# The second gate round of a dense expert layer, split into two halves of 32 first keys and spread among the expert blocks

## The chip, the cores and the metric

One core of a Trainium2 chip runs the whole program. The metric is the device time of one execution in microseconds (us), the median over runs; lower is better.

## The reference, cut to what matters

The layer is a token mixer followed by a product-key retrieval over 128 x 128 = 16,384 single-neuron experts. Only the second part is touched here. Each of the 512 tokens has 8 heads, and each head chooses 16 experts by a pair of keys (first key i, second key j, expert 128 i + j) with a softmax gate:

```python
out = sum over 8 heads, 16 choices of  gate * gelu(x . u_tab[expert]) * v_tab[expert]
```

with rows of 1024 values in `u_tab` and `v_tab`, 64 MB each.

## The kernel before, in words

**Two ways to do the same thing.** Tokens 0 to 255 (two tiles of 128) are done by gathering: the POOL engine (GpSimd) fetches the chosen rows by indirect DMA, 256 "rows" in all, where a row is one 128 x 1024 f32 tile (0.524 MB) of U and one of V. DVE (VectorE) multiplies and reduces a U tile with the token tile (`product_row`, line 1004), and 32 rows later adds the V tile, weighted (`add_row`, line 1025). A ring of 6 tiles holds each table, so POOL fetches row n + 6 only when DVE is done with row n. Tokens 256 to 511 (DENSE = 256) are done densely: all of U and V pass through PE (TensorE), which needs the gate of every (token, expert) pair as a matrix.

**The dense part is two rounds of 64 first keys**, r = 0 and r = 1. A block is the 128 experts of one first key. In each round:

- U phase: 32 jobs `("act", r, k)` of two blocks each, PE line 1173. PE writes gelu inputs into a PSUM bank.
- V phase: 64 jobs `("expert", r, i)`, PE line 1226, which multiply the weighted activations `X[:, i, :]` with V block i and add into four PSUM banks that stay put until the end.
- Gate round: 32 jobs `("gate", r, n)`, groups of 8 tokens, PE line 1386: 16 products of 64 columns each. Their operands are one-hot matrices that DVE builds from the chosen keys: `first_key` (line 1038), the second keys `ohj` (line 1049), and `ohi` = first-key one-hots times gate pieces (line 1050), then a drain that releases PE (`s_oh`, line 1055). Two buffers of each.

SP (SyncE) loads U and V blocks in pairs of 1.05 MB into a ring of 4 pairs (line 474), each when PE is done with the pair four before it.

**The order.** PE, ACT and DVE each follow a fixed order. PE and ACT walk one list, made by `static_jobs`; the list is: round-0 U phase, gate round 0, round-0 V phase, gate round 1, round-1 U phase, round-1 V phase. In round 0 the gate round follows the U phase, and DVE multiplies gates into X (`dense_weights`, line 1074). In round 1 the gates come first: ACT (ScalarE) copies each gate bank into X (line 659), and when PE has filled an "act" bank, ACT applies gelu in place (line 656, `s_gl`), and DVE multiplies it with X (`gated_gelu`, line 1084) and frees the bank. Jobs use four banks in turn.

DVE walks a loop over n = 0 to 287 (line 1127). Each pass does `product_row(n)` if n < 256 and `add_row(n - 32)` if n >= 32. Other work is hung on values of n, ahead of the row: one `choose_gathered` (top-k and index work of a head) at n = 2, 18, ..., 210; gate round 0 at n = 80; gate round 1 at n = 140, all 32 groups in one go; `gated_gelu(k)` at n = 141 + 15k // 8, so k = 0 to 31 spread over rows 141 to 199; the layer norm of the first finished tile (`finish`) after row 160; `dense_scale`, which needs PE's end, after row 272. ACT's list also holds the `gelu` jobs of the gathered units (16 rows each).

Of the kernel before, what the change touches and what calls it, by code (L numbers as in the profile page):

```python
# [5 lines left out]
P = 128  # L6
# [5 lines left out]
PH, TOPK, NK = 8, 16, 128  # L12
# [5 lines left out]
DENSE = (NT - GATHERED) * P  # L18
# [46 lines left out]
def static_jobs():  # L65
# [92 lines left out]

    during = {(0, 2): 0, (0, 9): 1, (0, 20): 2, (0, 28): 3, (1, 6): 8, (1, 15): 9, (1, 23): 10, (1, 31): 11}

    def dense_first_half(r):
        for n in range(HALF // 2):
            add("act", r, n, by="act" if r == 0 else "dve")
            if (r, n) in during:
                jobs.append(("gelu", (during[r, n],), None))
            if (r, n) == (0, 24):
                jobs.append(("gates", (), None))
            if (r, n) == (0, 29):
                add("selT", 0, by="act")
                add("selT", 1, by="act")  # L170

    def gate_round(r):
        for n in range(GROUPS):
            add("gate", r, n, by="dve" if r == 0 else "act")
# [42 lines left out]
def layer(nc, x, w_in, sgu_ln_w, sgu_ln_b, sgu_w_s, sgu_b, decay_fwd, decay_bwd, gn_w, w_out, ln1_w, ln1_b,  # L217
# [9 lines left out]
    JOBS, USED, FRONT = static_jobs()  # L227
    BANK = {(kind,) + arg: (b, n) for kind, arg, _, b, n in JOBS}

    ctx = ExitStack()  # L230
    with ctx:
# [31 lines left out]
        def w_full(g):  # L263
# [43 lines left out]
        dring = [y[:, 2048:4096], big[:, 6 * D:8 * D], big[:, 14 * D:16 * D], xT1[:, 0:2048]]  # L307
        ohj = wr[:, :].bitcast(f16).rearrange("p (b q n t) -> p b q n t", b=2, q=2, t=4)
        lookd = wr[:, :].bitcast(bf16)
# [4 lines left out]
        lookg = work[:, 0:256].bitcast(bf16)  # L314
        alpha_ident = ohi[:].rearrange("p b q c n t -> p (b q c n t)")[:, 0:2 * P].bitcast(f32)
        eqi = [work[:, 256 * k:256 * k + 256].bitcast(f16).rearrange("p (q n t) -> p q n t", q=2, t=4)
               for k in range(2)]
# [22 lines left out]
        wgt = sb("wgt", [P, 2, TOPK])  # L340
        sel = sb("sel", [P, 2, 2, PH, TOPK])
        gated = sb("gated", [P, 2 * PH, TOPK])
        dsum = sb("dsum", [P, 2 * PH])
# [41 lines left out]
        s_gates, s_selT = sem("gates_ready"), sem("selT_ready")  # L385
        s_oh = sem("onehots_ready")
        s_act, s_wgtd = sem("dense_gelu_ready"), sem("dense_weights_ready")
# [159 lines left out]
        def _(act):  # L547
# [13 lines left out]
            for kind, arg, by, b, n in JOBS:  # L561
# [93 lines left out]
                elif kind == "act":  # L655
                    A.activation(bank, bank, ACT.Gelu).then_inc(s_gl, 1)
                elif kind == "gate":
                    n_ = arg[1]
                    A.activation(X[:, :, 8 * n_:8 * n_ + 8], bank.rearrange("p (t i) -> p i t", t=8), ACT.Copy,
                                 scale=1.0 / GATE_SCALE).then_inc(free[b], 1)  # L660
                    if n_ == GROUPS - 1:
                        A.drain().then_inc(s_gx, 1)
                elif kind == "selT":
                    a = arg[0]
                    copy(selT[:, 0:2, a * P:(a + 1) * P], bank4[:, 0:2, :])
                    copy(gateT[0][:, a * P:(a + 1) * P], bank4[:, 2, :]).then_inc(free[b], 1)
                    A.drain().then_inc(s_selT, 1)
# [25 lines left out]
        def _(dve):  # L693
# [341 lines left out]

            def first_key(r, n):

                V.tensor_tensor(eqi[n % 2], spread(0, n, HALF), both(grid[:, r * HALF:(r + 1) * HALF, :], HALF),
                                ALU.is_equal)

            def gate_rows(r, n):

                g = r * GROUPS + n
                if n + 1 < GROUPS:
                    first_key(r, n + 1)
                if r == 1 and n >= 2:
                    b, used_ = BANK["gate", r, n - 2]
                    dve.wait_ge(full[b], used_ + 1)
                V.tensor_tensor(ohj[:, g % 2], spread(1, n, NK), both(grid[:], NK), ALU.is_equal)  # L1049
                V.tensor_tensor(ohi[:, g % 2].rearrange("p q c n t -> p q c (n t)"),  # L1050
                                eqi[n % 2].rearrange("p q n t -> p q (n t)").unsqueeze(2).broadcast_to(
                                    [P, 2, PIECES, HALF * 4]),
                                pieces[:, 2 * n:2 * n + 2].rearrange("p q c t -> p (q c) t").unsqueeze(2).broadcast_to(
                                    [P, 2 * PIECES, HALF, 4]), ALU.mult)
                fence().then_inc(s_oh, 1)  # L1055

            def gate_pieces():
# [10 lines left out]
            def dense_weights(n):  # L1068
                b, used_ = BANK["gate", 0, n]
                dve.wait_ge(full[b], used_ + 1)  # L1070
# [56 lines left out]
            for n in range(ROWS + LAG):  # L1127
# [7 lines left out]
                if n == 67:  # L1135
                    dense_gates()
                for r in range(2):
                    if n == ROUND_ROW[0] and r == 0:
                        dve.wait_ge(s_selT, 2)
                        gate_pieces()  # L1140
                    if n == ROUND_ROW[r]:
                        first_key(r, 0)
                        fence()
                        for g in range(GROUPS):
                            gate_rows(r, g)
                            if g and r == 0:
                                dense_weights(g - 1)
                        if r == 0:
                            dense_weights(GROUPS - 1)
                            fence().then_inc(s_wgtd, 1)  # L1150
                for k in products_after(n):
# [16 lines left out]
        def _(pe):  # L1168
# [44 lines left out]
            for kind, arg, by, b, n in JOBS:  # L1213
# [166 lines left out]
                elif kind == "gate":  # L1380
                    r, n_ = arg
                    g = r * GROUPS + n_
                    pe.wait_ge(s_oh, g + 1)
                    for t in range(8):
                        for c in range(PIECES):
                            last = T.matmul(bank[:, t * HALF:(t + 1) * HALF], ohj[:, g % 2, t // 4, :, t % 4],  # L1386
                                            ohi[:, g % 2, t // 4, c, :, t % 4],
                                            start=(c == 0), stop=(c == PIECES - 1))
                last.then_inc(full[b], 1)
                if kind == "query0" or (kind == "query" and arg[1] == 1):  # L1390
# [44 lines left out]
```

## Time and profile before

| what | us |
|---|---|
| median of 3 runs (lowest, highest) | 1541.63 (1539.1, 1546.96) |
| the profiled execution, its own time | 1545.35 |
| its span in the profile | 1543.3 |
| PE busy (share of the span) | 1352.5 (88%) |
| DVE busy | 1174.4 (76%) |
| POOL busy | 658.3 (43%) |
| ACT busy | 203.1 (13%) |
| DMA | 444.15 MB, mean 288 GB/s |

The span is the stretch from the first to the last instruction that the profiler recorded; the execution's own time has 2.05 us around it. Busy shares are means over stages with different limits. The stages here, by what PE does, are: round-0 U phase to 658, gate round 0 to 731.7, round-0 V phase to 962.7, gate round 1 to 1023.7, round-1 U phase to 1245.6, round-1 V phase to 1465.5, and after that the last gathered rows on DVE and the output.

### The profile page before, as it was taken

The numbers are of one execution on the slowest core, as the hardware profiler recorded it, in microseconds if no ns is written. First come the engines' busy times: TensorE is split into PE (matmuls) and PEld (weight loads), VectorE is DVE, ScalarE is ACT, GpSimd is POOL, SyncE is SP. The second block draws the span as 40 slices with busy tenths as digits, with TensorE's granted clock in tenths as the row PEclk, the third lists the DMA queues.
The fourth block names the chain that finished last, engine by engine and source line by source line (L and its number), as shares of the span: only waits on it lengthen the run. The fifth ranks groups of instructions, "written<-read, shape, count | busy, mean of one in ns | idle before, by whom it ended". The sixth has DMA issues, their size and how long they took to land.

```text
span 1543.3 us, 17009 instructions
## 1 busy us (share of the span) xinstructions
PE 1352.5 (88%) x5906; PEld 950.0 (62%) x5906; DVE 1174.4 (76%) x2515; ACT 203.1 (13%) x320; POOL 658.3 (43%) x548
## 2 busy tenths in 40 slices
PE   8999989999999997655989999589999999999900
PEld 6787754788888886544434444578888854444400
DVE  5736336778888898589986867968898786765788
ACT  4233010211201011110000000221011010000010
POOL 2243101141434355400556555015566756566672
PEclk9999999999999997755989999579999999999955
DMA  6311423366888899900899999429999999999995
GB/s 230 138 56 55 183 64 119 105 221 228 323 340 338 322 354 379 380 28 1 304 412 413 414 413 414 161 93 349 414 393 414 413 414 413 413 414 413 412 352 211
DMA packets 118276, 444.15 MB, mean 288 GB/s; under 512 B 11568, under 2 KB 24368, under 8 KB 101808
## 3 DMA queue, kind: packets, MB, share of 16 engines
q0 software_dynamic: 73728, 268.47, 45.1%
q1 hardware_dynamic: 43888, 173.56, 29.0%
q8 instruction: 47, 0.77, 0.2%
q10 hardware_dynamic: 576, 1.05, 0.2%
q14 instruction: 37, 0.30, 0.1%
HBM read 440.93 MB, written 2.10 MB: 287 GB/s over the span
## 4 chain that ended last, share of the span: by engine, by line
PE 40%; DVE 21%; DMA 20%; POOL 7%; issue 6%; DVEq 4%; ACT 1%; another core or an unknown queue 1%; SPq 0%; ACTq 0%
PE ps L1173 28%; DMA big<-in_peer_v_dram,idx 17%; PE ps L1190 7%; DVE y L1025 5%; POOL big L535 4%; DVE big L1004 3%; POOL big L525 3%; DMA big<-in_peer_u_dram,idx 3%; DVE ohi L1050 2%; DVEq L1055 2%; DVE pool_mem L1074 1%; DVE wr L1049 1%; PE ps L1332 1%; PE ps L1313 1%; PE ps L1359 1%
## 5 line engine op out<-in xcount | busy, mean ns | idle before, releaser
L525 POOL DMA_INDIRECT big<-in_peer_u_dram,idx x256 | 296.2, 1157 | 605.5 <-DVE dots L1004 478.4
L1025 DVE SCALAR_TENSOR_TENSOR y<-big,wgt,y 128x1024 f32<-128x1024 f32 x256 | 328.3, 1282 | 57.0 <-DMA big<-in_peer_v_dram,idx 42.6
L1004 DVE CUSTOM_DVE_ANT_0 big<-big,xh 128x1024 f32<-128x1024 f32 x256 | 311.7, 1224 | 72.2 <-DMA big<-in_peer_u_dram,idx 43.1
L535 POOL DMA_INDIRECT big<-in_peer_v_dram,idx x256 | 301.1, 1176 | 118.0 <-issue 70.0
L1173 PE MATMUL ps<-xT,big 128*128 128x256 f32 x1024 | 230.1, 384 | 12.4 <-issue 12.3
L1173 PEld LDWEIGHTS ps<-xT,big 128*128 128x128 f32 x1024 | 197.5, 193 | 42.3 <-issue 15.1
L1226 PE MATMUL ps<-big,pool_mem 128*128 128x512 f32 x512 | 222.3, 592 | 0.0
L1226 PEld LDWEIGHTS ps<-big,pool_mem 128*128 128x128 f32 x512 | 97.3, 190 | 122.5 <-issue 122.5
L1386 PE MATMUL ps<-ohi,wr 128*128 128x64 f16 x1024 | 73.6, 241 | 60.1 <-DVEq L1055 60.1
L1226 PE MATMUL ps<-xT,pool_mem 128*128 128x512 f32 x256 | 116.6, 605 | 5.1 <-issue 5.1
L1226 PE MATMUL ps<-y,pool_mem 128*128 128x512 f32 x256 | 114.3, 600 | 0.8 <-DVEq L1150 0.8
L1173 PE MATMUL ps<-xT,y 128*128 128x256 f32 x512 | 114.0, 381 | 0.0
L1173 PE MATMUL ps<-xT 128*128 128x256 f32 x512 | 113.1, 379 | 0.0
L1386 PEld LDWEIGHTS ps<-ohi,wr 128*128 128x128 f16 x1024 | 64.6, 124 | 69.8 <-issue 69.7
L1173 PEld LDWEIGHTS ps<-xT,y 128*128 128x128 f32 x512 | 97.7, 191 | 13.3
L1173 PEld LDWEIGHTS ps<-xT 128*128 128x128 f32 x512 | 97.3, 190 | 13.2
L1173 PE MATMUL ps<-xT,pool_mem 128*128 128x256 f32 (+1 forms) x512 | 101.5, 357 | 1.8 <-ACTq L623 1.5
L1173 PEld LDWEIGHTS ps<-xT,pool_mem 128*128 128x128 f32 x512 | 87.3, 193 | 12.0 <-issue 2.4
L1226 PEld LDWEIGHTS ps<-xT,pool_mem 128*128 128x128 f32 x256 | 49.5, 193 | 69.6 <-issue 69.6
L1226 PEld LDWEIGHTS ps<-y,pool_mem 128*128 128x128 f32 x256 | 49.2, 193 | 62.4 <-issue 61.4
L403 POOL TENSOR_TENSOR weight_parts<-big,weight_parts 128x1024 fp32r<-128x1024 f32 x20 | 49.0, 2473 | 85.6 <-ACT weight_parts L551 85.5
L1190 PE MATMUL ps<-weight_parts,x_hi 128*128 128x512 f32 x320 | 82.9, 404 | 0.8 <-ACT weight_parts L551 0.8
(214 smaller groups left out, 1260.6 us busy)
## 6 DMA issues: line engine op xcount, KB each, us to landing
big<-u_pairs_dram SPq DMA_DIRECT2D x32, 1024.0 KB
big<-v_pairs_dram SPq DMA_DIRECT2D x32, 1024.0 KB
y<-u_pairs_dram SPq DMA_DIRECT2D x16, 1024.0 KB
xT<-u_pairs_dram SPq DMA_DIRECT2D x16, 1024.0 KB
y<-v_pairs_dram SPq DMA_DIRECT2D x16, 1024.0 KB
xT<-v_pairs_dram SPq DMA_DIRECT2D x16, 1024.0 KB
big<-in_w_in_dram SPq DMA_DIRECT2D x24, 512.0 KB, 5.7
pool_mem<-in_peer_w_q_dram SPq DMA_DIRECT2D x12, 1024.0 KB, 7.5
```

The costliest lines, as they stand in the source:

```text
L403: return engine.tensor_tensor(w_lo(g)[:, ks, :], w_full(g)[:, ks, :], w_hi(g)[:, ks, :].bitcast(f32), ALU.subtract)
L525: nc.gpsimd.indirect_dma_start(urow[n % RING], None, peer_u2, bass.IndirectOffsetOnAxis(ap=idx[:, u, e:e + 1], axis=0)).then_inc(s_u[n % R ...
L535: nc.gpsimd.indirect_dma_start(vrow[n % RING], None, peer_v2, bass.IndirectOffsetOnAxis(ap=idx[:, u, e:e + 1], axis=0)).then_inc(s_v[n % R ...
L1004: V.tensor_tensor_reduce(out=urow[n % RING], in0=urow[n % RING], in1=xh[:, u // PH * D:(u // PH + 1) * D], scale=1.0, scalar=0.0, op0=ALU. ...
L1025: V.scalar_tensor_tensor(acc_rows[t], vrow[n % RING], wgt[:, u % 2, e:e + 1], acc_rows[t], ALU.mult, ALU.add).then_inc(s_vadd, 1)
L1049: V.tensor_tensor(ohj[:, g % 2], spread(1, n, NK), both(grid[:], NK), ALU.is_equal)
L1050: V.tensor_tensor(ohi[:, g % 2].rearrange("p q c n t -> p q c (n t)"), eqi[n % 2].rearrange("p q n t -> p q (n t)").unsqueeze(2).broadcast_to(
L1055: fence().then_inc(s_oh, 1)
L1173: last = T.matmul(dst, lhs(i), rhs(i), start=(i == 0), stop=(i == n - 1))
L1190: last = T.matmul(dst, *((a, b_) if x_left else (b_, a)), start=(n == 0 and k == 0), stop=(n == 2 and k == KC - 1))
L1226: last = T.matmul(acc[a][:, half * 512:(half + 1) * 512], X[:, i, a * P:(a + 1) * P], rows_v[:, half * 512:(half + 1) * 512], start=False, ...
L1386: last = T.matmul(bank[:, t * HALF:(t + 1) * HALF], ohj[:, g % 2, t // 4, :, t % 4], ohi[:, g % 2, t // 4, c, :, t % 4], start=(c == 0), s ...
```

## The change

Gate round 1 is no longer one block of work. It becomes 32 "team" jobs `("team", 1, s, m)`: half s (first keys 64 + 32 s onwards, 32 of them), m = 0 to 15 for groups of 16 tokens. Each has 32 products of 32 columns. Half 0 stands in the list before V blocks 33, 35, ..., 63 of round 0; half 1 stands before U jobs 0 to 15 of round 1. On DVE, half 0 is hung on rows 111 + 15m // 8 and half 1 on rows 141 + 15m // 8; `gated_gelu(k)` moves to row 142 + 15k // 8. The one-hots of the second keys have three buffers (two in `wr`, one in `sel`), first-key buffers take 16 tokens. Gate round 0 stays as it is. Six gelu jobs of the gathered units change place in the list.

```diff
-ROUND_ROW = (80, 140)
+ROUND_ROW = 80
+QUARTER = HALF // 2
+TEAMS = DENSE // 16
+SPREAD = ((1, 0), (1, 1))
+def team_rows(r, s):
+    first = {(0, 1): ROUND_ROW + 1, (1, 0): ROUND_ROW + 31, (1, 1): ROUND_ROW + 61}[r, s]
+    return [first + m * 15 // 8 for m in range(TEAMS)]
+def teams_after(n):
+    return [(r, s, m) for r, s in SPREAD for m, row in enumerate(team_rows(r, s)) if row == n]
 def products_after(n):
-    return [k for k in range(HALF // 2) if n == ROUND_ROW[1] + 1 + k * 15 // 8]
+    return [k for k in range(HALF // 2) if n == ROUND_ROW + 62 + k * 15 // 8]
...
-    during = {(0, 2): 0, (0, 9): 1, (0, 20): 2, (0, 28): 3, (1, 6): 8, (1, 15): 9, (1, 23): 10, (1, 31): 11}
+    during = {(0, 2): 0, (0, 9): 1, (0, 20): 2, (0, 28): 3, (1, 3): 8, (1, 10): 9, (1, 19): 10, (1, 27): 11}
     def dense_first_half(r):
         for n in range(HALF // 2):
+            if r == 1 and n < TEAMS:
+                add("team", 1, 1, n, by="act")
             add("act", r, n, by="act" if r == 0 else "dve")
...
         for n in range(HALF):
+            if r == 0 and n >= QUARTER + 1 and (n - QUARTER) % 2:
+                m = (n - QUARTER) // 2
+                add("team", 1, 0, m, by="act")
+                if m in between:
+                    jobs.append(("gelu", (between[m],), None))
             jobs.append(("expert", (r, n), None))
+    between = {1: 6, 9: 7}
     dense_first_half(0)
-    gate_round(0)
-    dense_second_half(0, range(4, 8))
-    gate_round(1)
+    gate_round()
+    dense_second_half(0, range(4, 6))
     dense_first_half(1)
...
-                elif kind == "gate":
-                    n_ = arg[1]
-                    A.activation(X[:, :, 8 * n_:8 * n_ + 8], bank.rearrange("p (t i) -> p i t", t=8), ACT.Copy,
+                elif kind == "team":
+                    _, s, m = arg
+                    if m == 0:
+                        act.wait_ge(s_vblkd, QUARTER * (s + 1))
+                    A.activation(X[:, QUARTER * s:QUARTER * (s + 1), 16 * m:16 * m + 16],
+                                 bank.rearrange("p (t i) -> p i t", t=16), ACT.Copy,
                                  scale=1.0 / GATE_SCALE).then_inc(free[b], 1)
-                    if n_ == GROUPS - 1:
+                    if m == TEAMS - 1:
                         A.drain().then_inc(s_gx, 1)
...
+            def team_rows_of(r, s, m):
+                g = TEAM0[r, s] + m
+                keys = grid[:, r * HALF + s * QUARTER:r * HALF + (s + 1) * QUARTER, :]
+                V.tensor_tensor(eq16, selT[:, 0, 16 * m:16 * m + 16].rearrange("p (q t) -> p q t", q=4).unsqueeze(
+                    2).broadcast_to([P, 4, QUARTER, 4]), keys.unsqueeze(1).broadcast_to([P, 4, QUARTER, 4]),
+                    ALU.is_equal)
+                fence()
+                if g >= 2:
+                    b, used_ = BANK[TEAM[g - 2]]
+                    dve.wait_ge(full[b], used_ + 1)
+                V.tensor_tensor(ohi16[:, g % 2].rearrange("p q c n t -> p q c (n t)"),
...
+                                    [P, 4 * PIECES, QUARTER, 4]), ALU.mult)
+                for side in range(2):
+                    e = 2 * g + side
+                    if e >= 3 and e % 2:
+                        dve.wait_ge(s_ohd, (e - 3) // 2 + 1)
+                    elif e >= 3:
+                        b, used_ = BANK[TEAM[(e - 3) // 2]]
+                        dve.wait_ge(full[b], used_ + 1)
+                    V.tensor_tensor(ohj3[e % 3], spread(1, 2 * m + side, NK), both(grid[:], NK), ALU.is_equal)
+                    fence().then_inc(s_oh, 1)
...
                 b, _ = BANK["act", 1, n]
-                if n == 0:
-                    dve.wait_ge(s_gx, 1)
+                if n % TEAMS == 0:
+                    dve.wait_ge(s_gx, n // TEAMS + 1)
                 dve.wait_ge(s_gl, n + 1)
...
+                for r, s, m in teams_after(n):
+                    team_rows_of(r, s, m)
                 for k in products_after(n):
                     gated_gelu(k)
...
+                elif kind == "team":
+                    r, s, m = arg
+                    g = TEAM0[r, s] + m
+                    for t in range(16):
+                        e = 2 * g + t // 8
+                        if t % 8 == 0:
+                            pe.wait_ge(s_oh, GROUPS + e + 1)
+                        for c in range(PIECES):
+                            last = T.matmul(bank[:, t * QUARTER:(t + 1) * QUARTER], ohj3[e % 3][:, t // 4 % 2, :, t % 4],
+                                            ohi16[:, g % 2, t // 4, c, :, t % 4],
+                                            start=(c == 0), stop=(c == PIECES - 1))
+                        if t == 7:
+                            last.then_inc(s_ohd, 1)
```

## Rows read from the trace of the kernel before

**Rows 1.** Windows, five stages: busy us of each engine, TensorE clock, DMA share, GB/s.
```profile
731.70:844.40 112.70, 107.61 (x237) 46.64 (x238) 93.15 (x171) 3.18 (x5) 67.57 (x61) 0.94 0.94 370
844.40:962.70 118.30, 118.27 (x276) 52.06 (x274) 86.35 (x162) 3.40 (x6) 64.88 (x58) 1.00 1.02 414
962.70:1023.70 61.00, 36.63 (x512) 32.23 (x513) 55.70 (x100) 18.52 (x31) 3.40 (x3) 0.54 0.29 114
1023.70:1135.10 111.40, 111.40 (x517) 97.98 (x514) 88.46 (x181) 12.51 (x21) 55.82 (x47) 0.99 0.91 353
1135.10:1465.50 330.40, 330.40 (x1025) 194.37 (x1023) 253.77 (x402) 31.96 (x51) 209.88 (x175) 1.00 1.02 412
```

**Rows 2.** Windows of line 1025 (xN counts `add_row`): us, DVE busy, clock, DMA, GB/s.
```profile
731.70:844.40 112.70, 39.73 (x31) 0.94 0.94 370
844.40:1158.20 313.80, 78.22 (x61) 0.91 0.84 333
1158.20:1465.50 307.30, 101.34 (x79) 1.00 1.02 413
1465.50:1493.70 28.20, 20.53 (x16) 0.56 0.95 352
1493.70:1543.30 49.60, 26.97 (x21) 0.50 0.68 243
```

**Rows 3.** Timeline of DVE, end of the second gate round: start us, us, what.
```profile
1019.53 0.42 DVE L1038 TENSOR_TENSOR work<-selT,grid 128x512 f16<-128x512 f16 x1
1019.88 0.69 DVE L1049 TENSOR_TENSOR wr<-selT,grid 128x1024 f16<-128x1024 f16 x1
1020.48 0.68 DVE L1050 TENSOR_TENSOR ohi<-work,pieces 128x1024 f16<-128x1024 f16 x1
1021.28 0.69 DVE L1049 TENSOR_TENSOR wr<-selT,grid 128x1024 f16<-128x1024 f16 x1
1021.89 0.68 DVE L1050 TENSOR_TENSOR ohi<-work,pieces 128x1024 f16<-128x1024 f16 x1
```

**Rows 4.** Timeline of all engines, last gate group and first round-1 U blocks.
```profile
1022.75 1.16 PE L1386 MATMUL ps<-ohi,wr 128*128 128x64 f16 x16 [0.26 <-DVEq L1055]
1023.72 7.94 PE L1173 MATMUL ps<-xT,y 128*128 128x256 f32 x32
1031.50 13.98 PE L1173 MATMUL ps<-xT,big 128*128 128x256 f32 x64
1032.38 0.69 DVE L1084 TENSOR_TENSOR pool_mem<-ps,pool_mem 128x512 f32<-128x512 f32 x1 [7.22 <-ACT ps L656]
1032.99 1.22 DVE L1004 CUSTOM_DVE_ANT_0 big<-big,xh 128x1024 f32<-128x1024 f32 x1
1045.31 7.07 PE L1173 MATMUL ps<-xT 128*128 128x256 f32 x32
```

**Rows 5.** Timeline of DVE around one choose_gathered and one row.
```profile
1052.36 0.29 DVE L884 MAX8 top<-pool_mem 128x8 f32<-128x128 f32 x1
...
1062.01 0.68 DVE L1084 TENSOR_TENSOR pool_mem<-ps,pool_mem 128x512 f32<-128x512 f32 x1
1062.60 1.22 DVE L1004 CUSTOM_DVE_ANT_0 big<-big,xh 128x1024 f32<-128x1024 f32 x1
...
1065.16 1.23 DVE L1004 CUSTOM_DVE_ANT_0 big<-big,xh 128x1024 f32<-128x1024 f32 x1
```

**Rows 6.** Timeline of DVE, the first token tile finished after row 160.
```profile
1109.36 1.29 DVE L730 BATCH_NORM_STATS2 st<-y 128x6 f32<-128x512 f32 x2
...
1116.52 0.69 DVE L1084 TENSOR_TENSOR pool_mem<-ps,pool_mem 128x512 f32<-128x512 f32 x1
```

**Rows 7.** Windows at the restart of PE at 1023.7: busy, clock, DMA, GB/s.
```profile
1023.00:1026.00 3.00, 3.00 (x22) 2.65 (x20) 2.16 (x3) 0.73 (x2) 1.74 (x1) 0.61 0.03 8
1026.00:1029.00 3.00, 3.00 (x16) 2.64 (x15) 0.00 (x0) 0.00 (x0) 0.94 (x1) 1.00 0.71 209
```

**Rows 8.** Timeline of PE, V blocks 32 and 33 of round 0.
```profile
852.64 7.03 PE L1226 MATMUL ps<-y,pool_mem 128*128 128x512 f32 x16
```

More of the change, by code:

```diff
@@ L170, in dense_first_half, with gate_round @@
                 add("selT", 1, by="act")
-    def gate_round(r):
+    def gate_round():
         for n in range(GROUPS):
-            add("gate", r, n, by="dve" if r == 0 else "act")
+            add("gate", n, by="dve")
     def dense_second_half(r, units):
@@ L228, in layer @@
     BANK = {(kind,) + arg: (b, n) for kind, arg, _, b, n in JOBS}
+    TEAM = [("team",) + rs + (m,) for rs in SPREAD for m in range(TEAMS)]
+    TEAM0 = {rs: k * TEAMS for k, rs in enumerate(SPREAD)}
     ctx = ExitStack()
@@ L308, in layer @@
         ohj = wr[:, :].bitcast(f16).rearrange("p (b q n t) -> p b q n t", b=2, q=2, t=4)
+        ohj3 = [ohj[:, 0], ohj[:, 1]]
         lookd = wr[:, :].bitcast(bf16)
@@ L314, in layer @@
         lookg = work[:, 0:256].bitcast(bf16)
+        ohi16 = ohi[:].rearrange("p b q c n t -> p b (q c n t)").rearrange(
+            "p b (q c n t) -> p b q c n t", q=4, c=PIECES, t=4)
         alpha_ident = ohi[:].rearrange("p b q c n t -> p (b q c n t)")[:, 0:2 * P].bitcast(f32)
+        eq16 = work[:, 0:256].bitcast(f16).rearrange("p (q n t) -> p q n t", q=4, t=4)
         eqi = [work[:, 256 * k:256 * k + 256].bitcast(f16).rearrange("p (q n t) -> p q n t", q=2, t=4)
@@ L1034, in spread, with first_key, gate_rows @@
                     [P, 2, width, 4])
[L1036 to L1043, printed above, removed]
-                if n + 1 < GROUPS:
[L1045 to L1050, printed above, removed]
+            def first_key(n):
+                V.tensor_tensor(eqi[n % 2], spread(0, n, HALF), both(grid[:, 0:HALF, :], HALF), ALU.is_equal)
+            def gate_rows(n):
+                if n + 1 < GROUPS:
+                    first_key(n + 1)
+                V.tensor_tensor(ohj[:, n % 2], spread(1, n, NK), both(grid[:], NK), ALU.is_equal)
+                V.tensor_tensor(ohi[:, n % 2].rearrange("p q c n t -> p q c (n t)"),
                                 eqi[n % 2].rearrange("p q n t -> p q (n t)").unsqueeze(2).broadcast_to(
@@ L1068, in dense_weights @@
             def dense_weights(n):
-                b, used_ = BANK["gate", 0, n]
+                b, used_ = BANK["gate", n]
                 dve.wait_ge(full[b], used_ + 1)
@@ L1136, in _ @@
                     dense_gates()
[L1137 to L1150, printed above, removed]
+                if n == ROUND_ROW:
+                    dve.wait_ge(s_selT, 2)
+                    gate_pieces()
+                    first_key(0)
+                    fence()
+                    for g in range(GROUPS):
+                        gate_rows(g)
+                        if g:
+                            dense_weights(g - 1)
+                    dense_weights(GROUPS - 1)
+                    fence().then_inc(s_wgtd, 1)
+                for r, s, m in teams_after(n):
+                    team_rows_of(r, s, m)
                 for k in products_after(n):
@@ L1380, in _ @@
                 elif kind == "gate":
-                    r, n_ = arg
-                    g = r * GROUPS + n_
-                    pe.wait_ge(s_oh, g + 1)
+                    n_ = arg[0]
+                    pe.wait_ge(s_oh, n_ + 1)
                     for t in range(8):
                         for c in range(PIECES):
-                            last = T.matmul(bank[:, t * HALF:(t + 1) * HALF], ohj[:, g % 2, t // 4, :, t % 4],
-                                            ohi[:, g % 2, t // 4, c, :, t % 4],
+                            last = T.matmul(bank[:, t * HALF:(t + 1) * HALF], ohj[:, n_ % 2, t // 4, :, t % 4],
+                                            ohi[:, n_ % 2, t // 4, c, :, t % 4],
                                             start=(c == 0), stop=(c == PIECES - 1))
+                elif kind == "team":
[11 more added lines that the diff above has]
+                            last.then_inc(s_ohd, 1)
                 last.then_inc(full[b], 1)
```

7 lines of the change are left out of this document (6 added, 1 removed).

## The prediction

> **What bounds the kernel now.** I read the windows by stage first, then the count of rows, then the timeline at the seams. From 962.7 to 1023.7 us PE does the second gate round: 61.0 us, 36.6 busy, clock at 0.54, while DMA falls to 114 GB/s; in the stages around it DMA moves 353 to 414 GB/s and PE is never idle [rows 1]. That hole is what the change is aimed at. After it everything is full: PE runs 330.4 us without a gap from 1135.1 to its end at 1465.5, with DMA at 413 GB/s [rows 1]. The counts of line 1025 say where the gathered rows stand. DVE stands at row 80 at 731.7, and each count of `add_row` is a row, so row 111 begins at 844.4 (31 on), row 172 at 1158.2 (61 on), row 251 stands at PE's end (79 on), row 267 at 1493.7 (16 on), and from there it is 49.6 us to the end [rows 2]. So the end is set by the two together: PE must finish, and DMA must have fetched the rows, while POOL can run only 6 rows ahead of DVE.
>
> A second thing to see is how DVE already waits for PE in the round-1 U phase. Its first `gated_gelu` (line 1084) waited 7.22 us for the gelu of the first act job [rows 4]. Before, that costs little, because PE then runs up to four banks ahead.
>
> **Terms, from the rows.**
> - A row of DVE with both tables and no wait: 1062.60 to 1065.16, 2.56 us. A `choose_gathered`: 1052.36 to 1062.01, 9.65 us. A `gated_gelu`: 0.6 us to the row behind it [rows 5]. `finish` of the first tile: 1109.36 to 1116.52, 7.2 us [rows 6].
> - A team on DVE: the operations keep their sizes (512 elements for the first keys, 1024 for `ohi`, 1024 for each `ohj`), but `ohj` comes twice. Successive starts lie 0.35 us after the first-key operation, 0.60 after `ohj`, and 0.80 after `ohi` where a drain stands between, so a drain adds 0.20 [rows 3]. Then 0.55 + 0.60 + 0.80 + 0.80 = 2.75 us. PE starts 0.86 us after the last operation ahead of it starts (1021.89 to 1022.75 [rows 3, 4]), so 0.55 + 0.60 + 0.86 = 2.01 us after the team's start; the second side is ready 0.80 later, under PE's first half.
> - A team on PE: 16 products take 1022.75 to 1023.72, 0.97 us, at the lower of the clock's two levels (0.5, or 1.2 GHz) [rows 4, 7]. A team has 32 of half the columns, with as many weight loads of the same 128 x 128. No row shows 32 columns. If the loads set the pace it is 1.94 us, if the columns and the clock do, 0.97; with stalls perhaps 2.3. I take 1.94, the pace of the nearest row, since the loads are unchanged. The Trainium skill, page "TensorE: Matmul & The Clock Gate", section "LDWEIGHTS (loading the stationary operand)", says that a load's time goes with the columns of the stationary operand; that speaks against the split, and by its 107 ns a load, as an estimate, a team would take 3.4 us. The 61 ns a pair in the row is faster than that, and the row decides.
> - An act job: two take 1031.50 to 1045.31, 6.91 us each. From its end 0.88 us to the start of `gated_gelu` (ACT's gelu between), and 0.61 on to the row [rows 4].
>
> **Part A, V blocks 33 to 63 with 16 teams between.** PE starts block 32 at 852.64, and 32 blocks last to 962.7, 3.44 us each [rows 1, 8]. After block 32 (856.1) come 31 blocks and 16 teams: 106.6 + 31.0 = 137.6 us, to 993.7. DVE needs, from row 111 at 844.4, 30 rows, 16 teams and two choices (rows 114 and 130): 76.8 + 44.0 + 19.3 = 140.1, to 984.5 and 2.0 more for the first one-hots of half 1: close behind, not ahead. DMA has 60 tiles of 0.524 MB and 16 pairs of 1.05 in it, 48 MB in 140 us, 345 GB/s against the 414 it reached there [rows 1], so it no longer sets this stage; for gathers that come late I add 3 us. Part A ends at 996.7. The two-teams guard (`ohi16` has two buffers) never binds before that, and ACT's copies of 0.6 us are hidden under the blocks. SP's pair loads are issued by PE's progress, four pairs deep, and cost nothing; their cover is a PE that is now slower.
>
> **Part B, U jobs 0 to 15 with 16 teams.** This is the step that decides. PE's order is team k, act k, team k+1. DVE's is team k at row 141 + 15k // 8, `gated_gelu(k)` one row later, and team k+1 usually one row after that. `gated_gelu(k)` waits for act k (`s_gl`), and team k+1 stands behind it on DVE; PE can't start act k+1 without team k+1. So the two engines take turns, and the four act banks are of no more use. One turn, from a team's start to the next one's: 2.01 (one-hots) + 1.94 (team) + 6.91 (act) + 0.88 (gelu) + 0.61 (`gated_gelu`) + 2.56 (the row between) = 14.91 us, against 6.91 before.
>
> In each turn PE idles some 6 us. The clock: in the gate round it stood at 0.54 [rows 1], and on the restart it was 0.61 in the first 3 us and 1.00 in the next [rows 7]; the first act job took 7.94 where a later one takes 7.07 [rows 4]. I charge that 0.87 us per turn: 15.78. The Trainium skill, same page, section "HAM oscillation — how this bites in real kernels", has the rule that a kernel with waits between short bursts starts each burst cold. By that rule the 0.87 is paid in each turn; without it in none, and the sum would be 12 us less.
>
> 15k // 8 steps by one from k = 0 to 1 and from 8 to 9: there team k+1 comes before `gated_gelu(k)`, and two jobs go in one turn of 24.63 (15.78 + 1.94 + 6.91). So 12 turns of 15.78 and 2 of 24.63: 238.6 us. On the same path lie the choice at row 146 (9.65) and `finish` after row 160 (7.2); the choice at row 162 stands while PE works, and 2.75 + 2.56 + 9.65 = 14.96 against the 12.6 that PE and ACT need costs 2.3. Sum 257.8. From PE's first team to the end of act 15 the one-hots at the front (2.01) and the row at the back (4.05) drop out: 251.7 us. PE is done with act 15 at 1248.4, where before it was 1135.1 [rows 1]: 113 us late. The gates of the gathered units (`gelu` 6 to 9 in ACT's list) wait for rows that DVE has passed by then; nothing.
>
> **After that** no team is left. PE needs its 330.4 us again: 1578.8. DVE is at row 172 with U tile 178 and V tile 146 next to fetch: 188 tiles and 44 pairs, 98.6 + 46.1 = 144.7 MB. At 413 GB/s DMA moves 136.5 MB by PE's end, which leaves 8 MB, 16 tiles: DVE is at row 266 or 267. From row 267 it took 49.6 us [rows 2]: 1628.4. So part of the 113 us comes back, 28 us, because the rows are 15 further on at PE's end. The span grows by 85 us: 1630 by the profiled execution's own 1545.35, and against the median of 1541.6, from which the profiled one differs by 0.2%, **1627 us**.
>
> **Rivals.**
> - *DVE runs ahead and the turns don't form* (the other side). Speaking for it: the guard lets DVE be two teams ahead, and the hole in DMA goes. Then part B goes by DVE's work: 4.80 (1.875 rows) + 2.75 + 0.6 + 1.7 (choices, finish) = 9.8 a job, 157 us, to 1154; PE ends at 1484, and with the same tail the median is 1532. It decides if `gated_gelu(k)` finds act k done, which needs PE ahead of DVE by a job; the order of the lists forbids it, since team k+1 is behind `gated_gelu(k)`. 0.06, of which a third would not be told from no change: I call 0.5% the least that a measurement of this kernel tells.
> - *PE stays at the low clock all through part B.* 16 act jobs at twice 6.91 add 111 us, less the 12 charged: 1725. For it: 6 us of idleness in each 16. Against: full clock 3 us after the restart [rows 7]. 0.04.
> - *PE halts as in round 0.* From 731.7 to 852.64 there were 32 blocks, 110.1 us by the later pace, so 10.9 were lost [rows 1, 8], only part of them to the clock. The change gives PE 512 more products and loads while DMA is busy; two more such halts make 1649. 0.08.
>
> **The numbers.** My forecast has 0.82. Its own bounds: teams on PE at half price take 15 off part B and let DVE end part A 7 earlier, no clock cost 12: down to 1593. Clock at twice its cost, teams at 2.3 us and part A held by the gathers as before (118 us and 44 of teams) add 12 + 12 + 12: 1663. With the halts inside, 1590 to 1664. Faster 0.04, same 0.02, slower 0.94.
>
> **What would show it.** In the changed profile: act jobs of round 1 in pairs of 6 us idle and 9 us busy from about 997 to 1248, the idleness ended by DVE's drain behind `ohj`; `gated_gelu` 0 to 15 waiting for line 656's gelu; DMA near 200 GB/s there; PE's end 113 us later and the stretch behind it some 50 us. I am wrong if PE runs teams and act jobs back to back, or if part A ends far from 997.

## The result, and the profile after

The changed kernel takes 1641.22 us (median of 8 runs, 1637.11 to 1644.66) against 1542.68 for the kernel before in the same runs: a ratio of 1.064, 95% interval 1.062 to 1.066. That is 98.5 us slower. The forecast was 1627 us, slower, with a range of 1590 to 1664.

The page of the changed kernel, its span and the busy shares of the engines:

```profile
span 1638.5 us, 18132 instructions
PE 1377.5 (84%) x6418; PEld 965.5 (59%) x6418; DVE 1197.3 (73%) x2547; ACT 203.1 (12%) x320; POOL 669.5 (41%) x548
```

PE has 512 more products and is busy 25 us longer, DVE 23 us, but their shares fell from 88% and 76%: of the 95 us that the span grew by, 70 us are added idleness of PE and 72 us added idleness of DVE.

Its windows by stage; the columns are those of [rows 1]: us, then PE, PEld, DVE, ACT and POOL busy with counts, TensorE clock, DMA share, GB/s.

```profile
843.20:989.00 145.80, 130.94 (x762) 65.99 (x760) 132.80 (x239) 15.92 (x26) 75.51 (x63) 0.94 0.94 361
989.00:1239.90 250.90, 155.78 (x1024) 130.62 (x1025) 139.50 (x258) 24.65 (x41) 76.64 (x59) 0.78 0.60 199
1239.90:1290.00 50.10, 50.10 (x234) 44.09 (x233) 39.56 (x80) 7.84 (x13) 24.75 (x21) 1.00 0.91 341
1290.00:1570.40 280.40, 280.32 (x793) 150.28 (x791) 206.09 (x315) 20.93 (x33) 176.25 (x144) 1.00 1.02 412
1239.90:1570.40 330.50, 330.42 (x1025) 194.37 (x1023) 245.65 (x393) 28.77 (x46) 201.00 (x164) 1.00 1.00 401
1570.40:1638.50 68.10, 0.00 (x0) 0.00 (x0) 58.48 (x80) 8.04 (x15) 34.19 (x29) 0.54 0.74 258
```

Read against [rows 1]: the hole of 61.0 us is gone, since PE goes from the last V block (988.2) to the first U job (990.3) almost at once. In its place stands a stretch of 250.9 us in which PE is busy for 155.8, the clock is at 0.78 and DMA moves 199 GB/s. Then come the same 330.5 us without a gap as before, with DMA at 341 GB/s in the first 50 and at 412 from there on, 401 on the mean, and 68.1 us behind PE's end.

The windows of line 1055, which is `add_row` in the changed kernel (line 1025 before), to be read against [rows 2]:

```profile
843.20:1239.90 396.70, 76.86 (x60) 0.84 0.72 258
1239.90:1570.40 330.50, 108.55 (x85) 1.00 1.00 401
1570.40:1638.50 68.10, 42.86 (x34) 0.54 0.74 258
```

85 rows pass in the 330.5 us, and 34 are left at PE's end, where the kernel before had 37.

The timeline of one turn in part B, all engines but for PE's weight loads and POOL (start us, us, engine, line, what; in brackets the idle time before and who ended it). Lines 1223 and 1446 are the U jobs and the teams on PE, 683 is ACT's gelu, 1135 `gated_gelu`, 1034 and 1055 the row, 1086 and 1105 the one-hots:

```profile
1053.17 0.69 PE L1446 MATMUL ps<-ohi,wr 128*128 128x32 f16 x16 [5.75 <-DVEq L1106]
1054.44 8.14 PE L1223 MATMUL ps<-xT,y 128*128 128x256 f32 x32
1062.62 0.58 ACT L683 ACTIVATE ps<-ps 128x512 f32<-128x512 f32 x1 [7.38 <-PE ps L1223]
1063.23 0.69 DVE L1135 TENSOR_TENSOR pool_mem<-ps,pool_mem 128x512 f32<-128x512 f32 x1 [6.84 <-ACT ps L683]
1063.84 1.22 DVE L1034 CUSTOM_DVE_ANT_0 big<-big,xh 128x1024 f32<-128x1024 f32 x1
1066.36 0.43 DVE L1086 TENSOR_TENSOR work<-selT,grid 128x512 f16<-128x512 f16 x1
1067.82 1.49 DVE L1105 TENSOR_TENSOR wr<-selT,grid 128x1024 f16<-128x1024 f16 x2
1068.68 1.43 PE L1446 MATMUL ps<-ohi,wr 128*128 128x32 f16 x32 [6.10 <-DVEq L1106]
```

The U job ends at 1062.6, ACT's gelu follows, `gated_gelu` had waited 6.84 us for it, then DVE does one row (1063.84 to 1066.36), then the one-hots of the next team, and PE, idle for 6.10 us, starts that team at 1068.68. From team to team it is 15.5 us. That is the step named in part B of the prediction: over the whole of part B, `gated_gelu` (line 1135) waited 14 times for ACT's gelu, 93.9 us in all, and PE waited 13 times for DVE's one-hots, 94.6 us in all.

The longest waits of PE for DVE there stand where other work lies in the turn: the choice at row 146, the layer norm after row 160, the choice at row 162 (timeline of PE):

```profile
1011.28 1.44 PE L1446 MATMUL ps<-ohi,wr 128*128 128x32 f16 x32 [5.75 <-DVEq L1106]
1036.53 0.69 PE L1446 MATMUL ps<-ohi,sel 128*128 128x32 f16 x16 [15.38 <-DVEq L1106]
1164.40 1.44 PE L1446 MATMUL ps<-ohi,wr 128*128 128x32 f16 x32 [13.45 <-DVEq L1106]
1182.46 0.69 PE L1446 MATMUL ps<-ohi,sel 128*128 128x32 f16 x16 [7.95 <-DVEq L1106]
```

An ordinary turn has 5.75 us of idleness; 15.38 is 9.6 more, 13.45 is 7.7 more, 7.95 is 2.2 more.

### The profile page after: what moved, and what is told of

It reads as the page before. It is cut to its first block, busy times and chain, and to the rows that moved or that the text cites. A ratio compares the mean times of both kernels' runs of the same rounds, so it can differ in the third digit from the quotient of the medians.

```text
span 1638.5 us, 18132 instructions
## 1 busy us (share of the span) xinstructions
PE 1377.5 (84%) x6418; PEld 965.5 (59%) x6418; DVE 1197.3 (73%) x2547; ACT 203.1 (12%) x320; POOL 669.5 (41%) x548
## 4 chain that ended last, share of the span: by engine, by line
PE 48%; DVE 22%; DMA 12%; issue 6%; POOL 5%; DVEq 5%; ACT 1%; another core or an unknown queue 1%; SPq 0%; ACTq 0%; POOLq 0%
PE ps L1223 34%; DMA big<-in_peer_v_dram,idx 9%; PE ps L1240 6%; DVE y L1055 5%; DVE big L1034 3%; DMA big<-in_peer_u_dram,idx 3%; POOL big L562 3%; POOL big L552 2%; PE ps L1276 2%; PE ps L1446 2%; DVE pool_mem L1125 1%; DVEq L1057 1%; DVE wr L1074 1%; DVE ohi L1075 1%; DVE ohi L1093 1%
## 5 line engine op out<-in xcount | busy, mean ns | idle before, releaser
L552 POOL DMA_INDIRECT big<-in_peer_u_dram,idx x256 | 315.7, 1233 | 700.3 <-DVE dots L1034 578.5
L562 POOL DMA_INDIRECT big<-in_peer_v_dram,idx x256 | 292.8, 1144 | 110.0 <-issue 70.2
L1223 PE MATMUL ps<-xT,big 128*128 128x256 f32 x1024 | 242.9, 398 | 12.4 <-issue 12.2
L1223 PEld LDWEIGHTS ps<-xT,big 128*128 128x128 f32 x1024 | 205.1, 201 | 45.0 <-issue 15.1
L1276 PE MATMUL ps<-big,pool_mem 128*128 128x512 f32 x512 | 225.9, 597 | 0.0
L1223 PE MATMUL ps<-xT 128*128 128x256 f32 x512 | 121.2, 398 | 0.0
L1223 PEld LDWEIGHTS ps<-xT 128*128 128x128 f32 x512 | 102.5, 201 | 15.2
L1135 DVE TENSOR_TENSOR pool_mem<-ps,pool_mem 128x512 f32<-128x512 f32 x32 | 22.1, 691 | 112.9 <-ACT ps L683 109.9
L1446 PE MATMUL ps<-ohi,wr 128*128 128x32 f16 x688 | 29.1, 193 | 74.2 <-DVEq L1106 73.8
```

The costliest lines, as they stand in the source:

```text
L552: nc.gpsimd.indirect_dma_start(urow[n % RING], None, peer_u2, bass.IndirectOffsetOnAxis(ap=idx[:, u, e:e + 1], axis=0)).then_inc(s_u[n % R ...
L562: nc.gpsimd.indirect_dma_start(vrow[n % RING], None, peer_v2, bass.IndirectOffsetOnAxis(ap=idx[:, u, e:e + 1], axis=0)).then_inc(s_v[n % R ...
L1135: V.tensor_tensor(x3, ps[:, b, :].rearrange("p (i n) -> p i n", i=2), x3, ALU.mult).then_inc(free[b], 1)
L1223: last = T.matmul(dst, lhs(i), rhs(i), start=(i == 0), stop=(i == n - 1))
L1276: last = T.matmul(acc[a][:, half * 512:(half + 1) * 512], X[:, i, a * P:(a + 1) * P], rows_v[:, half * 512:(half + 1) * 512], start=False, ...
L1446: last = T.matmul(bank[:, t * QUARTER:(t + 1) * QUARTER], ohj3[e % 3][:, t // 4 % 2, :, t % 4], ohi16[:, g % 2, t // 4, c, :, t % 4], star ...
```

## The experiments

Part B is given below from its first U job to act 16 where windows are shown; line numbers of the experiments differ a little from the changed kernel's. Two theories stood from the start. **Turns**: PE and DVE wait for each other in part B because `gated_gelu(k)` stands between team k and team k+1 on DVE. **Own cost**: the teams as such are too dear (second-key one-hots built twice, twice the products on PE, more work among rows whose DMA is full).

### 1. The product one row later

```diff
-    return [k for k in range(HALF // 2) if n == ROUND_ROW + 62 + k * 15 // 8]
+    return [k for k in range(HALF // 2) if n == ROUND_ROW + 63 + k * 15 // 8]
```

> Every gated_gelu(k) is hung one row later, so that team k+1 stands ahead of it on DVE. Theory (the two engines take turns because gated_gelu(k) stands between team k and team k+1): the turns are gone, a U job of part B takes about 9.8 us by DVE's own work, part B ends at about 1147 in the profile, PE at 1478, the run takes about 1540 us, no slower than the kernel before. Rival (the teams' own cost: ohj built twice, twice the products on PE, more instructions, among rows whose DMA is full): one row more or less changes nothing, 1630 to 1645 us.

1549.7 us, ratio to the kernel before 1.005 (1.003 to 1.007). Of the 98 us some 91 are gone by one number in one line. The window of part B in this kernel:

```profile
987.80:1151.20 163.40, 136.12 (x999) 117.17 (x997) 140.80 (x260) 24.55 (x41) 73.01 (x60) 0.91 0.82 299
```

It lasts 163.4 us instead of 250, by the same work. The theory of turns holds. The teams' own cost can't be the 98 us, since every team is still there. The time is 10 us above what I expected; PE ended at 1481.6, near the 1478 expected, and the run has 64.3 us behind it.

### 2. The product first on a shared row

```diff
-    return [k for k in range(HALF // 2) if n == ROUND_ROW + 62 + k * 15 // 8]
+    return [k for k in range(HALF // 2) if n == ROUND_ROW + 63 + k * 15 // 8]
...
-                for r, s, m in teams_after(n):
-                    team_rows_of(r, s, m)
                 for k in products_after(n):
                     gated_gelu(k)
+                for r, s, m in teams_after(n):
+                    team_rows_of(r, s, m)
```

> gated_gelu(k) one row later as in the first run, but where a team and a product share a row the product comes first, so it still stands ahead of team k+1, now with no row between them. Theory: the 12 turns stay, each without the 2.56 us of the row, so part B is 31 us shorter than in the changed kernel and the run takes about 1610 us. Rival (it is the row on which the product hangs, not its place ahead of the next team, that counts): the same time as the first run. Rival (the teams' own cost): 1630 to 1645 us.

1596.12 us (2 runs), ratio 1.034 (1.031 to 1.038): same rows as experiment 1, 46 us slower. So it is the place ahead of the next team that counts, not the row. Its turn (timeline, all engines):

```profile
1050.85 0.58 ACT L683 ACTIVATE ps<-ps 128x512 f32<-128x512 f32 x1 [8.69 <-PE ps L1223]
1051.46 0.69 DVE L1135 TENSOR_TENSOR pool_mem<-ps,pool_mem 128x512 f32<-128x512 f32 x1 [5.57 <-ACT ps L683]
1052.07 0.42 DVE L1086 TENSOR_TENSOR work<-selT,grid 128x512 f16<-128x512 f16 x1
1054.38 1.44 PE L1446 MATMUL ps<-ohi,wr 128*128 128x32 f16 x32 [3.57 <-DVEq L1106]
1055.66 9.13 PE L1223 MATMUL ps<-xT,big 128*128 128x256 f32 x32
```

From 1054.38 to the next team at 1068.01 it is 13.6 us; the row has moved out of the chain, and PE's idleness in an ordinary turn has fallen from 5.75 to 3.22. The window of its part B:

```profile
988.80:1200.60 211.80, 156.60 (x998) 130.65 (x996) 140.79 (x260) 24.65 (x41) 73.00 (x60) 0.84 0.68 235
```

The run is 14 us faster than expected. Part B is 37.8 us shorter, where I had expected 31: PE's waits of 15.38 and 13.45 us are 8.55 and 6.11 here, more than the row's 2.5 less each, since the choice at row 146 and the layer norm after row 160 now stand ahead of `gated_gelu(2)` and `gated_gelu(10)`, in the time when PE works; I had left them on the path. Another 4.4 us are gone from the stretch behind PE's end, which took 63.7.

### 3. Half 1 in a block, half 0 spread

```diff
-    return [first + m * 15 // 8 for m in range(TEAMS)]
+    return [first + (m * 15 // 8 if s == 0 else 0) for m in range(TEAMS)]
...
-            if r == 1 and n < TEAMS:
-                add("team", 1, 1, n, by="act")
...
+    for m in range(TEAMS):
+        add("team", 1, 1, m, by="act")
     dense_first_half(1)
```

> Half 0 stays among the V blocks, the 16 teams of half 1 are done in one go at row 141, ahead of the U jobs. Theory: part A ends at 989 as in the changed kernel, the block takes 16 x 2.75 = 44 us, the U jobs then take 6.9 us each without turns; PE ends at about 1475, the run takes 1540 to 1548 us, so half 0 among the V blocks costs next to nothing. Rival (the teams' own cost, in either half): about half of the 98 us stays, 1590 us.

1552.96 us, ratio 1.006 (1.004 to 1.007), 5 us above the range that I expected. The block took 43.7 us and PE ended at 1475.6, both as expected. But the stretch behind PE's end was longer than in experiment 1. Windows of `add_row`, in the block and behind PE's end:

```profile
989.00:1032.70 43.70, 0.00 (x0) 0.54 0.23 92
1475.60:1553.10 77.50, 47.51 (x37) 0.53 0.76 275
```

37 rows are left at PE's end, as before the change, and it takes 77.5 us to do them. In the spread kernels 31 to 34 are left.

### 4. All teams in a block

Both halves at row 140, where gate round 1 stood.

```diff
-    return [first + m * 15 // 8 for m in range(TEAMS)]
+    return [ROUND_ROW + 60 for m in range(TEAMS)]
...
+    for h in range(2):
+        for m in range(TEAMS):
+            add("team", 1, h, m, by="act")
     dense_first_half(1)
```

> All 32 teams are done in one go at row 140, where the kernel before has its second gate round; nothing is spread. It prices the team format alone. Theory: DVE needs 32 x 2.75 = 88 us for what took 32 x 1.75 = 56, PE waits for it, so the run is 30 us slower than the kernel before, 1570 to 1575 us. Rival (the teams' own cost is what made the change slow): 1620 us or more.

1571.77 us (2 runs), ratio 1.019 (1.015 to 1.023). Two teams in succession on PE (timeline):

```profile
966.84 0.69 PE L1442 MATMUL ps<-ohi,sel 128*128 128x32 f16 x16 [1.29 <-DVEq L1102]
969.58 0.69 PE L1442 MATMUL ps<-ohi,wr 128*128 128x32 f16 x16 [1.29 <-DVEq L1102]
```

2.74 us a team, the 2.75 of the sum; in the kernel before a group took 1.75 (0.35 + 0.60 + 0.80 by [rows 3]). The teams' own cost is 1 us each on DVE, 29 us in all when nothing hides it. It isn't the 98.

### 5. The product two rows later

```diff
-    return [k for k in range(HALF // 2) if n == ROUND_ROW + 62 + k * 15 // 8]
+    return [k for k in range(HALF // 2) if n == ROUND_ROW + 64 + k * 15 // 8]
```

> Every gated_gelu(k) two rows later than in the change, one more than in the first run. In the first run part B took 164 us for 16 U jobs, 10.2 each. Theory (with the turns gone, DVE's own work sets part B): more slack brings nothing, 1547 to 1553 us, part B 160 to 168. Rival (what is left of the coupling still holds PE back): part B falls towards PE's own 8.0 us a job, 128 us, and the run to 1515 to 1535 us.

1536.42 us, ratio 0.998 (0.996 to 0.999). I expected no difference to experiment 1 and was wrong. Part B took 156.3 us against 163.4. In experiment 1 `gated_gelu` (line 1135) had still waited for ACT's gelu in part B, this long and this often:

```profile
  ACT ps L683: 8.2, 4
```

(us in all, times), and in this kernel it waited for none there. The window of part B:

```profile
984.70:1141.00 156.30, 135.24 (x999) 117.65 (x997) 143.23 (x263) 24.54 (x41) 77.84 (x61) 0.91 0.84 315
```

DVE is busy for 143 of 156 us, and PE's idleness is three waits for DVE's one-hots, of 7.9, 5.9 and 7.1 us, next to the choice at row 146, the layer norm and the choice at row 162. So from here on DVE's own work sets part B, not before.

### 6. The second one-hots left out

Experiment 1's kernel, with the second side of each team not built:

```diff
-                    V.tensor_tensor(ohj3[e % 3], spread(1, 2 * m + side, NK), both(grid[:], NK), ALU.is_equal)
+                    if side == 0:
+                        V.tensor_tensor(ohj3[e % 3], spread(1, 2 * m + side, NK), both(grid[:], NK), ALU.is_equal)
```

> The first run's kernel, but the second keys' one-hots of the second side of each team are not built, so half of the tokens' gates are read from an old buffer: this part of the computation is left out. It takes 0.6 us of DVE's 2.75 from each team. Theory (DVE's own work sets part B and PE's waits in part A): part B is 8 to 12 us shorter, PE ends 10 to 20 us earlier, the run takes 1530 to 1542 us. Rival (PE's doubled products or the full DMA are what is left): 1547 to 1553 us.

1537.79 us, ratio 0.999 (0.997 to 1.001), 12 us below experiment 1. PE ended 14.8 us earlier in the profile. Part B itself was only 3.2 us shorter (160.2 against 163.4), less than the 8 to 12 expected, and part A 1.6. The other 9.9 us lie ahead of part A, where the edit changes nothing: PE began V block 32 at 836.3 against 846.2. Of this 4.0 us stand already at V block 0, and the rest follows from a halt of PE around 785 us, which experiment 1's profile has and this one hardly. So the 12 us can't be put down to DVE's shorter work. The short gain in part B fits experiment 5: in this kernel `gated_gelu` still waited for ACT's gelu.

### 7. Half 0 two rows earlier

Experiment 1's kernel with:

```diff
-    first = {(0, 1): ROUND_ROW + 1, (1, 0): ROUND_ROW + 31, (1, 1): ROUND_ROW + 61}[r, s]
+    first = {(0, 1): ROUND_ROW + 1, (1, 0): ROUND_ROW + 29, (1, 1): ROUND_ROW + 61}[r, s]
```

> The first run's kernel with the teams of half 0 hung two rows earlier (from row 109), the list of PE unchanged. In part A of the changed kernel PE waited 3.8, 5.6 and 4.6 us for DVE's one-hots. Theory (those waits come from DVE being level with PE): they shrink and PE is done with the V blocks 5 to 12 us earlier, but DVE reaches row 141 no sooner and part B takes that much longer; the run stays within 5 us of the first run. Rival (the waits in part A are carried to the end): 1535 to 1543 us.

1550.15 us, ratio 1.007 (1.004 to 1.010), no different from experiment 1, as expected. The two profiles can't be compared in part A as they stand: in this one PE began V block 32 at 836.6 instead of 846.2, 2.0 us of it from V block 0 on and the rest for want of the halt in round 0. It ended the V blocks at 978.6 instead of 986.4, and then waited 5.1 us for the first team of half 1. The first U job began at 985.0 instead of 987.8. So PE came to the seam 7.8 us earlier and left it 2.8 us earlier: DVE is level with PE, and most of what PE gains there is lost at the seam. That the two earlier rows shorten part A by themselves is not shown.

### 8. Control: the kernel before with its product one row later

```diff
-    return [k for k in range(HALF // 2) if n == ROUND_ROW[1] + 1 + k * 15 // 8]
+    return [k for k in range(HALF // 2) if n == ROUND_ROW[1] + 2 + k * 15 // 8]
```

> The kernel before with its gated_gelu(k) one row later, a control for the first run: there nothing stands behind the product that PE waits for. Theory: within 3 us of the kernel before, since PE runs up to four banks ahead and DMA sets the rows. Rival (a later product is worth something by itself): over 5 us faster than the kernel before.

1541.11 us, ratio 1.000 (0.999 to 1.002). A later product is worth nothing where no team stands behind it.

### 9. The turns kept, other work taken out of them

In the changed kernel:

```diff
+    moved = {90: 8, 98: 9, 106: 10, 122: 11, 172: 12}
+    if n in moved:
+        units.append(moved[n])
-    if n % TOPK == 2 and n // TOPK + 2 < GUNITS:
+    if n % TOPK == 2 and n // TOPK + 2 < GUNITS and n // TOPK + 2 not in moved.values():
         units.append(n // TOPK + 2)
...
-                if n == PH * TOPK + LAG:
+                if n == PH * TOPK + LAG + 48:
```

> The changed kernel with its turns left as they are, but the layer norm of the first tile hung on row 208 instead of 160, and the choices of units 8 to 12 on rows 90, 98, 106, 122 and 172 instead of 98, 114, 130, 146 and 162. So part B loses what I counted on the path of its turns: 9.65 (choice at row 146), 7.2 (layer norm), 2.3 (choice at row 162). Theory: part B falls by 19 us, from 250 to 231, and part A by some 5; the run takes 1614 to 1624 us. Rival (these were hidden in the turns): part B stays at 245 to 250 and the run at 1636 to 1644.

1621.01 us, ratio 1.050 (1.047 to 1.054), 20 us less than the changed kernel. PE's waits at the places that were 15.38 and 13.45 us long (timeline of PE; 1449 is the team's line):

```profile
1023.54 0.69 PE L1449 MATMUL ps<-ohi,sel 128*128 128x32 f16 x16 [5.74 <-DVEq L1109]
1146.11 1.44 PE L1449 MATMUL ps<-ohi,wr 128*128 128x32 f16 x32 [6.29 <-DVEq L1109]
```

The three extra waits are gone: 15.38 is now 5.74, 13.45 is 6.29 and 7.95 is 5.75, 19.0 us in all. Part B from its first U job to act 16 fell by 15 us, from 249.6 to 234.5: PE's idleness fell by 18.6 (95.0 to 76.4), but its U jobs took 3.5 us more (136.8 to 140.3). In both kernels 13 of the 16 stand behind a wait; they took 9.14 us on the mean here and 8.87 in the changed kernel. Why is not shown.

### 10 and 11. Two rows later, with the same moves

Experiment 5's kernel with the layer norm moved alone (the last two lines of the diff above):

> The kernel with gated_gelu two rows later, and the layer norm of the first tile on row 208 instead of 160, behind the teams. Theory (DVE's own work sets part B): part B falls by 7 us, from 156 to 149, and the run to 1527 to 1532 us. Rival (DMA's total sets the end): PE ends 7 us earlier but the stretch behind it grows by as much, 1534 to 1538 us.

and with both moves:

> As the run before, and the choices of units 8 to 12 on rows 90, 98, 106, 122 and 172, so one choice leaves part A and two leave part B for stretches where DVE waits for DMA. Theory: part A ends 5 to 10 us earlier, part B takes 130 to 137 us (PE's own 8.0 a job is 128), PE ends near 1450 and the run takes 1508 to 1520 us. Rival (DMA's total sets the end): the stretch behind PE's end grows from 63 towards 78 us, 1528 to 1535 us.

With the layer norm moved: 1534.38 us, ratio 0.995 (0.993 to 0.996). Part B:

```profile
987.10:1135.90 148.80, 132.50 (x996) 116.30 (x994) 136.91 (x246) 24.43 (x41) 77.58 (x60) 0.93 0.87 330
```

148.8 us, 7.5 less than in experiment 5, as the 7.2 us of the layer norm have left it. But the time is only 2 us below experiment 5, and in the range of the rival, not in mine of 1527 to 1532. The profile doesn't bear the rival out: the stretch behind PE's end did not grow (62.3 us against 62.6). The profiled execution was the fastest of seven, so this stays open.

With both moves: **1509.73 us, ratio 0.978 (0.976 to 0.981)**, the fastest kernel of this study, 2.2% below the kernel before. Its part B, the stretch to PE's end, and the one behind it:

```profile
985.70:1113.90 128.20, 128.17 (x997) 113.43 (x995) 119.36 (x170) 24.43 (x41) 76.94 (x60) 1.00 0.99 376
1113.90:1444.40 330.50, 330.50 (x1025) 194.28 (x1023) 258.46 (x447) 28.99 (x47) 198.31 (x165) 1.00 1.01 404
1444.40:1508.90 64.50, 0.04 (x1) 0.00 (x0) 55.20 (x75) 7.93 (x14) 31.21 (x27) 0.54 0.72 263
```

PE is busy for all of the 128.2 us at full clock: 8.0 us a job, its own pace. DMA is at 376 GB/s instead of 199. Part A did not end earlier, though, as I had expected (at 984.8, against 982.5 in experiment 5 and 986.0 in experiment 10): PE had two waits in it of 7.2 and 5.4 us.

### 12. Control: both moves in the kernel before

The diff of experiment 9 in the kernel before.

> The kernel before with both moves, gate rounds as they were: the control for the two runs above. Theory: DMA fills every stage there but the hole, so DVE's work may stand anywhere: within 3 us of the kernel before. Rival (the moves are worth their time by themselves): 8 to 20 us faster than the kernel before.

1541.3 us, ratio 1.000 (0.998 to 1.001). The moves are worth nothing there. What they bring in experiment 11 they bring because part B is bound by DVE once its gate work is spread: DVE was busy there for 136.9 us in experiment 10 and for 119.4 in experiment 11, and PE's waits of 7.9 and 8.3 us are gone.

## Why the prediction was right

**The step that decides** was right. Part B was to run from 996.7 to 1248.4, 251.7 us; it ran from 989.0 to 1239.9, 250.9. The cause is shown from both sides: the product moved behind the next team takes 86 us off part B (experiment 1; 249.6 us from its first U job to act 16, then 163.4), moved between the same rows but ahead of it only 38 (experiment 2, 211.8). The teams by themselves cost 29 us (experiment 4), and a later product is worth nothing without teams behind it (experiment 8).

**Its terms** were off in ways that cancelled, and that 250.9 came within 1 us of 251.7 is luck: PE's waits took 2.8 us less than forecast, the 16 teams 12 us less, the 16 U jobs 14 us more. The chain of one turn without PE's work was to be 6.06 us and is 5.75. A team on PE was priced at 1.94 us, the pace of the gate round; it takes 1.07 us at full clock and 1.27 to 1.28 at the lower one (1011.28 to 1012.56). The weight loads alone do not set its pace: with 32 columns a product takes 40 ns at the low clock where 64 columns took 61, so the choice between the two ends fell on the wrong one. The figure of 107 ns a load that the Trainium skill's formula gives for 128 columns (page "TensorE: Matmul & The Clock Gate", section "LDWEIGHTS (loading the stationary operand)") is further off still: load and product together took 33 ns at full clock. The clock, on the other hand, cost more than the 0.87 us a turn: the 13 U jobs behind a wait took 8.87 us on the mean against 7.15 undisturbed, 1.7 us each. The 0.87 was read from one job, and that row was a low one: the same job behind the same gate round took 8.88 us in experiment 8 and 8.61 in experiment 12, where the kernel before has 7.94 [rows 4]. Three windows in succession from one restart show the clock:

```profile
1011.30:1014.30 3.00, 2.97 (x36) 2.59 (x37) 2.68 (x6) 0.60 (x1) 0.73 (x2) 0.50 0.81 311
1014.30:1017.30 3.00, 3.00 (x12) 2.52 (x12) 0.76 (x1) 0.00 (x0) 1.14 (x2) 0.80 0.68 199
1017.30:1020.30 3.00, 3.00 (x15) 2.64 (x14) 0.00 (x0) 0.00 (x0) 0.00 (x0) 1.00 0.58 175
```

The first is at the low level (0.50), the second mixed, the third at the full one, so the slow time reaches from the team into the U job. The rule of the Trainium skill, page "TensorE: Matmul & The Clock Gate", section "HAM oscillation — how this bites in real kernels", that bursts between waits each start cold, holds here: the 13 U jobs whose team had waited took 8.1 to 9.8 us, the three others 7.15.

**The extras on the path** (9.65, 7.2, 2.3) are there in the waits as 9.6, 7.7 and 2.2, and experiment 9 takes them out.

**Part A** was to end at 996.7 and ended at 989.0. PE started V block 32 at 840.3, 12 us earlier than in the profile before (3 from the stages ahead, 9 because this execution has no halt there), and its teams cost 14 us less; against that it idled 3.8, 5.6, 4.6 and 0.8 us, mostly for DVE, where I had allowed 3, and three restarts cost 5. DVE's own sum had the first one-hots of half 1 ready at 986.5, and PE began on them at 989.0. That DVE sets this seam, and not PE, is borne out where PE does halt in round 0: in experiment 1 PE started block 32 at 846.2, waited only 2.6 and 6.2 us in part A, and had its first U job at 987.8, 2.5 us before the changed kernel's.

**The stretch behind PE's end** was mis-sized, by the most: 49.6 us forecast, 68.1 measured. The step that failed is the count of DMA bytes. I put DVE at row 172 when act 16 starts and let DMA run at 413 GB/s all the way. But `gated_gelu(15)` hangs on row 170 by the changed list, so DVE had done row 169, with 170 next, and DMA averaged 401, as it moved only 341 in the first 50 us. That is 12 tiles too many: 4 for the two rows, 8 for 12 GB/s over 330.5 us. The tiles that are late are V tiles, one a row, and so the rows left at PE's end are 34 where the forecast has 21. The kernels agree on this: whatever part B did, 83 to 87 rows pass in the 330 us that PE needs from act 16 on, and the rest is 76 to 78 us where 36 or 37 rows are left at PE's end (the kernel before, its two controls, experiments 3 and 4), 62 to 69 us where it is 31 to 34. What made DMA slow in those first 50 us was not tried, but the traces point at DVE: there POOL's fetches of U tiles waited for `product_row` 20.1 us in the changed kernel, 17.6, 15.2 and 18.9 in experiments 1, 5 and 11 (DMA at 341, 364, 370 and 362 GB/s), and not at all in the kernel before and in experiments 3 and 4, whose gates come in a block (405 to 407 GB/s).

PE's end was to come 113 us later than before and came 105 later. So the forecast of 1628.4 for the span came 10.1 short of 1638.5: 8.5 too much up to act 16, 18.5 too little behind PE's end.

The rivals: DVE did not run ahead, PE did not stay at the low clock, and PE did not halt as in round 0 of the profile before (part A's 15 us of idleness are waits for DVE but for 0.8). Such halts around 785 us are in the profiles of the kernel before and of experiments 1, 2, 4, 5, 8 and 10, and hardly or not at all in the others. They come with the gates in a block and with the gates spread; what makes them was not found.

## What to carry to other kernels

When work is spread that two in-order engines share, write down both orders over one period and follow who waits for whom. A consumer that waits for job k must not stand ahead of the operands of job k+1 on the same engine; one row of slack was worth 91 us here, a second one some 12. After that, look for other work on the engine that has become the bound, in the very stretch, and move it to where DMA is the bound: it cost nothing there in the control (experiment 12), and took another 27 us off here (experiments 5 and 11).

## What the runs showed that I had not expected

- Products of 32 columns behind 128 x 128 f16 weight loads cost 33 ns each at full clock (32 in 1.07 us) and 40 ns at the low one, against 61 ns for 64 columns at the low one: the price falls with the columns, though not by half.
- A restart has no one price, and one row is not enough to read it from: behind a wait of 5.75 us or more and a team, 13 U jobs took 8.1 to 9.8 us, 8.87 on the mean; behind the gate round the first one took 7.94 [rows 4], 8.88 and 8.61 in three kernels; undisturbed it is 7.15 in part B. Waits of 3.22 us were enough as well: the U jobs behind them in experiment 2 took 8.8 to 9.4 us.
- The second row of slack mattered though the turns were gone: four waits of `gated_gelu`, 8.2 us in all, were gone with it, and part B was 7 us shorter.
